# One decoder step on one core: squares of attention's outputs taken by ScalarE from PSUM, turned key pages copied by VectorE, and the waits for the last key stores moved later

**Trace summary.** How to read it: one execution, slowest core, us unless ns; L and a number is a source line. 1 busy time by engine, 2 the same in 40 slices (tenths; PEclk the granted TensorE clock), 3 DMA queues, 4 the chain that set the end, 5 groups by cost and what they waited for, 6 DMA issues and landing times. The chain is left out here.

```text
span 1097.4 us, 18447 instructions
## 1 busy us (share of the span) xinstructions
PE 1046.6 (95%) x5674; PEld 849.1 (77%) x5675; DVE 680.6 (62%) x1322; ACT 523.1 (48%) x887; POOL 285.4 (26%) x681
## 2 busy tenths in 40 slices
PE   7999999999899998999978899999999999999994
PEld 5877878889577775788767788888888888887862
DVE  4548476441488847476657746654667698675658
ACT  4333243333478837322222435644465678565534
POOL 0632746820225250000000113322232323132100
PEclk9999999999899999999998999999999999999998
DMA  7231232204660154833333679667869799988454
GB/s 247 67 89 45 64 116 60 78 6 124 225 236 1 39 180 136 294 116 116 117 105 125 236 258 291 219 187 233 299 233 337 255 338 382 405 282 295 135 183 162
DMA packets 54166, 200.64 MB, mean 183 GB/s; under 512 B 12402, under 2 KB 18290, under 8 KB 47954
## 3 DMA queue, kind: packets, MB, share of 16 engines
q1 hardware_dynamic: 43298, 137.46, 35.4%
q0 software_dynamic: 7200, 26.43, 10.1%
q10 hardware_dynamic: 3600, 35.92, 8.3%
HBM read 163.49 MB, written 36.29 MB: 182 GB/s over the span
## 5 line engine op out<-in xcount | busy, mean ns | idle before, releaser
L2315 DVE TENSOR_TENSOR wlo<-raw,whi 128x1024 fp32r<-128x1024 f32 x192 | 221.7, 1220 | 43.1 <-ACT whi L2195 41.1
L2195 ACT ACTIVATE whi<-raw 128x1024 fp32r<-128x1024 f32 x184 | 179.4, 1049 | 30.8 <-PE psGU L2098 19.7
L2096 PE MATMUL psGU<-whi,exs 128*128 128x512 f32 x400 | 158.3, 396 | 4.2 <-DVE exs L2320 2.9
L2098 PE MATMUL psGU<-whi,exs 128*128 128x512 f32 x400 | 156.2, 390 | 0.0
L2097 PE MATMUL psGU<-wlo,exs 128*128 128x512 f32 x400 | 155.7, 389 | 0.0
L2096 PEld LDWEIGHTS psGU<-whi,exs 128*128 128x128 f32 x400 | 75.3, 188 | 19.8 <-issue 4.9
L2098 PEld LDWEIGHTS psGU<-whi,exs 128*128 128x128 f32 x400 | 75.1, 188 | 16.1
L2097 PEld LDWEIGHTS psGU<-wlo,exs 128*128 128x128 f32 x400 | 75.2, 188 | 15.1
L2047 POOL DMA_INDIRECT acc<-eyb,idxs x24 | 40.3, 1678 | 170.1 <-ACT eyb L2213 170.1
L2096 PE MATMUL psY<-whi,ehs 128*128 128x512 f32 x200 | 80.2, 401 | 0.2 <-DVE ehs L2371 0.2
L2098 PE MATMUL psY<-whi,ehs 128*128 128x512 f32 x200 | 78.3, 391 | 0.0
(11 more groups left out here) (465 smaller groups left out, 2224.0 us busy)
## 6 DMA issues: line engine op xcount, KB each, us to landing
raw<-in_moe_w_gate SPq DMA_DIRECT2D x16, 2048.0 KB, 9.7
raw<-in_moe_w_up SPq DMA_DIRECT2D x16, 2048.0 KB, 11.0
raw<-in_moe_w_down ACTq DMA_DIRECT2D x16, 2048.0 KB, 9.9
early<-in_w_in SPq DMA_DIRECT2D x27, 256.0 KB, 3.5
stg<-in_x_prompt SPq DMA_DIRECT2D x8, 512.0 KB, 4.1
kc<-in_cache_k SPq DMA_DIRECT2D x16, 256.0 KB, 5.7
mr<-in_w_out SPq DMA_DIRECT2D x8, 512.0 KB, 3.3
raw<-in_x_prompt SPq DMA_DIRECT2D x8, 512.0 KB, 5.1
```

Source lines behind the costliest of these rows:

```text
L2096: pe.matmul(out, hi, w_hi, start=(k == 0), stop=False)
L2098: last = pe.matmul(out, lo, w_hi, start=False, stop=(k == steps - 1))
L2195: nc.scalar.activation(whi[:, at], s.raw[:, at], ACT.Copy).then_inc(hi_made[i], 1)
L2315: nc.vector.tensor_tensor(wlo[:, at], s.raw[:, at], whi[:, at].bitcast(F32), ALU.subtract) \
```

**Starting point.**

| what | value |
| --- | --- |
| median time | 1100.76 us |
| the profiled execution: its time / its span | 1099.18 us / 1097.4 us |
| TensorE, VectorE, ScalarE, GpSimd busy over the span | 95%, 62%, 48%, 26% |
| attention's 32 steps | about 284 to 395 us of the span |
| busy in 340 to 360 us: TensorE, VectorE, ScalarE, GpSimd | 19.78, 18.18, 17.30, 11.69 us |
| granted TensorE clock in 280 to 290, 290 to 300, 300 to 400 us | 0.73, 0.93, 1.00 |
| in 286 to 426 us: ScalarE's 24 copies of key pages | 10.6 us, 450 ns each |
| there: ScalarE's 32 copies of outputs, 128x128 | 8.4 us, 262 ns each |
| there: ScalarE's 62 reads of the accumulator, 128x1 | 11.7 us, 190 ns each |
| there: GpSimd's squares and sums, 96 instructions on three lines | 25.5 + 9.3 + 2.3 us |

**Reference program.**

```python
h   = x @ w_in                       # columns [u_ssm | q | k | v]
# differential attention, 4 heads, causal, ALiBi bias
w   = softmax(q1 k1' * 64**-0.5 + bias) - lam * softmax(q2 k2' * 64**-0.5 + bias)
a   = w @ v                          # prompt: own keys; samples: gathered cache pages, then own keys
a   = a * rsqrt(mean(a * a, -1) + 1e-5) * subln_g * (1 - lam_init)   # over each head's 128 columns
s   = S5 scan of u, GELU, GLU
x   = LayerNorm(alpha * x + concat(a, s) @ w_out)
x   = LayerNorm(alpha * x + MoE(x))  # 16 experts, group-limited top-2
```

**Change tried.** The end of `project_scan` no longer waits for the last three stores; SyncE waits for them in `attend`, ahead of the loads of the key pages, and the filler matmuls are 2 instead of 6. ScalarE squares each output out of PSUM with an accumulated sum right behind its copy; GpSimd's squares are gone. VectorE copies the key pages of step n-2 in iteration n, behind the bias of step n+2, once step n-2 has been squared. Two of the last four value pages are loaded by SyncE instead of ScalarE.

```diff
--- before.py
+++ after.py
@@ -106,11 +106,12 @@
         Ex = [[maps[:, 4 + 2 * k + j, :] for j in range(2)] for k in range(2)]
         w = [s.raw[:, SHARE_AT + k * SEQ:SHARE_AT + (k + 1) * SEQ] for k in range(2)]
         wT = [s.raw[:, SHARE_AT + 2 * SEQ:SHARE_AT + 3 * SEQ], sb("wT1", [P, SEQ])]
+        s.kc = sb("kc", [P, NB_DEC * NPG, W])
         nm = sb("nm", [P, len(steps), 2])
         l1 = sb("l1", [P, len(steps)])
         rl1 = sb("rl1", [P, len(steps)])
         cf = sb("cf", [P, len(steps)])
-        sq = s.early[:, N + SEQ:N + SEQ + 3 * P].rearrange("p (b v) -> p b v", b=3)
+        sq = s.early[:, N + SEQ:N + SEQ + P]
         psS = [c.enter_context(nc.psum_tensor(f"psS{k}", [P, SEQ], F32)) for k in range(2)]
         psT = c.enter_context(nc.psum_tensor("psT", [P, SEQ], F32))
         psO = [c.enter_context(nc.psum_tensor(f"psO{k}", [P, 512], F32)) for k in range(2)]
@@ -167,6 +168,8 @@
                 for h in range(H):
                     if h == 2:
                         sp.wait_ge(tab_in, 16)
+                        for j in range(4):
+                            sp.wait_ge(s.sent[j], s.all_sent[j])
                         load_pages(sp, io, s, "cache_k", lambda n: s.kc[:, n, :], k_in)
                     if h > 0:
                         sp.dma_start(s.qT[h], s.qd[:, h, :]).then_inc(q_in[h], 16)
@@ -221,6 +224,7 @@
                 h, i = steps[n]
                 if n >= 2:
                     pe.wait_ge(out_kept, n - 1)
+                    pe.wait_ge(squared, n - 1)
                     if pages_of(n - 2):
                         pe.wait_ge(pages_kept, pages_before(n - 1))
                 if n == PAGE_STEP:
@@ -274,7 +278,7 @@
                         pe.wait_ge(vs_in, 16)
                         pe.wait_ge(m["v_early"], 16 * 8)
                     else:
-                        pe.wait_ge(out_kept, LAST)
+                        pe.wait_ge(squared, LAST)
                     for h in both:
                         pe.matmul(spO[h], new[h][0:NS, :], s.v[0:NS, QB, h * P:(h + 1) * P], start=True, stop=False)
                     for b in range(NB_DEC):
@@ -331,14 +335,10 @@
                             last = nc.gpsimd.tensor_copy(own_columns(s.qm, r, h, e, j), new[:, e, :, :])
                 last.then_inc(zeroed, 1)
                 pool.wait_ge(zeroed, 3)
-                done = Chain(pool, squared)
                 for h in range(H):
                     if h == H - 1:
                         pool.wait_ge(scored, 2 * LAST)
                         nc.gpsimd.memset(own[3], 0.0).then_inc(m["zeroed"], 1)
-                    pool.wait_ge(out_kept, QB * (h + 1))
-                    for a in range(0, QB, 3):
-                        square_rows(nc, done, s, sq, a, min(a + 3, QB), h)
                     if h == 1:
                         pool.wait_ge(scored, 2 * 2 * QB)
                         nc.gpsimd.memset(own[0], 0.0).then_inc(m["zeroed"], 1)
@@ -376,6 +376,19 @@
                     nc.vector.scalar_tensor_tensor(w[n % 2][:, 0:nk], Ex[n % 2][1][:, 0:nk], cf[:, n:n + 1],
                                                    Ex[n % 2][0][:, 0:nk], ALU.mult, ALU.add).then_inc(mixed, 1)
 
+                def keep_pages(n):
+                    dve.wait_ge(squared, n + 1)
+                    runs = pages_of(n)
+                    while runs:
+                        hp, page = runs[0]
+                        m = sum(x == hp for x, _ in runs)
+                        at = P * (1 + len(pages_of(n)) - len(runs))
+                        last = nc.vector.tensor_copy(s.kc[:, page:page + m, hp * P:(hp + 1) * P],
+                                                    psO[n % 2][:, at:at + m * P].rearrange("p (b c) -> p b c", b=m))
+                        runs = runs[m:]
+                        if not runs:
+                            last.then_inc(pages_kept, 1)
+
                 def s_bias(h):
                     dve.wait_ge(m["scored"], h + 1)
                     if h >= 2:
@@ -414,11 +427,14 @@
                     mix(n)
                     if n + 2 < LAST:
                         add_bias(n + 2)
+                    if n >= 2 and pages_of(n - 2):
+                        keep_pages(n - 2)
                     if n == LAST - 2:
                         dve.wait_ge(m["consts_in"], 48)
                         nc.vector.scalar_tensor_tensor(sg[:, :], sel[:, 1:2], s.nlam[:, 0:1], sel[:, 0:1],
                                                        ALU.mult, ALU.add).then_inc(m["sg_ready"], 1)
                         s_bias(0)
+                keep_pages(LAST - 2)
                 dve.wait_ge(m["sg_ready"], 1)
                 s_scale(0)
                 s_bias(1)
@@ -463,16 +479,10 @@
                     h, i = steps[n]
                     act.wait_ge(summed, n + 1)
                     nc.scalar.activation(s.o[:, i, h * P:(h + 1) * P], psO[n % 2][:, 0:P], ACT.Copy).then_inc(out_kept, 1)
-                    runs = pages_of(n)
-                    while runs:
-                        hp, page = runs[0]
-                        m = sum(x == hp for x, _ in runs)
-                        at = P * (1 + len(pages_of(n)) - len(runs))
-                        last = nc.scalar.activation(s.kc[:, page:page + m, hp * P:(hp + 1) * P],
-                                                    psO[n % 2][:, at:at + m * P].rearrange("p (b c) -> p b c", b=m), ACT.Copy)
-                        runs = runs[m:]
-                        if not runs:
-                            last.then_inc(pages_kept, 1)
+                    if n >= 1:
+                        act.wait_ge(squared, n)
+                    nc.scalar.activation(sq, psO[n % 2][:, 0:P], ACT.Square,
+                                         accum_out=s.ss[:, i, h:h + 1]).then_inc(squared, 1)
 
                 def s_exp(h):
                     act.wait_ge(m["negated"], h + 1)
@@ -492,9 +502,8 @@
                 keep_out(LAST - 2)
                 keep_out(LAST - 1)
                 act.wait_ge(mixed, LAST)
-                load_pages(act, io, s, "cache_v", v_page, m["v_late2"], V_SPLIT, V_SPLIT + 2)
                 s_exp(1)
-                load_pages(act, io, s, "cache_v", v_page, m["v_late2"], V_SPLIT + 2, NB_DEC * NPG)
+                load_pages(act, io, s, "cache_v", v_page, m["v_late2"], V_SPLIT, NB_DEC * NPG)
                 s_exp(2)
                 s_exp(3)
                 for h in range(H):
@@ -505,18 +514,7 @@
                                          accum_out=s.ss[0:NS, QB, h:h + 1]).then_inc(m["squared"], 1)
 
 
-def square_rows(nc, done, s, sq, a, b, h):
-
-    o, sq = s.o[:, a:b, h * P:(h + 1) * P], sq[:, 0:b - a, :]
-    done(nc.gpsimd.tensor_tensor(sq, o, o, ALU.mult))
-    n = P // 2
-    while n > 1:
-        done(nc.gpsimd.tensor_tensor(sq[:, :, 0:n], sq[:, :, 0:n], sq[:, :, n:2 * n], ALU.add))
-        n //= 2
-    done(nc.gpsimd.tensor_tensor(s.ss[:, a:b, h:h + 1], sq[:, :, 0:1], sq[:, :, 1:2], ALU.add))
-
-
-V_SPLIT = 12
+V_SPLIT = 14
 
 
 def load_pages(sp, io, s, cache, dst, done, first=0, end=NB_DEC * NPG):
@@ -653,7 +651,7 @@
         (xt_made, xt_high, xt_kept, w_free, w_high, w_split, tile_made, a_kept, id_in, lm_in, lm_sum, lm_exp, lam_seq) = (
             sem(n) for n in "xt_made xt_high xt_kept w_free w_high w_split tile_made a_kept id_in lm_in lm_sum lm_exp "
                             "lam_seq".split())
-        sent = [sem(f"stg_sent{i}") for i in range(4)]
+        sent = s.sent
         qp_in = [sem(f"qp_in{i}") for i in range(2)]
         early_in = sem("early_in")
         (par_in, e_ready, h_in, us_in, g_sent, out_sent, seq, cseq, dts, angles, exps, absd, sines, zeroed,
@@ -778,7 +776,8 @@
                 sp.wait_ge(out_sent, 32)
                 sp.wait_ge(early_in, 32)
                 for j in range(4):
-                    sp.wait_ge(sent[j], sum(loads_of(z) for z in range(j, len(staged), 4)))
+                    sp.wait_ge(sent[j], sum(loads_of(z) for z in range(j, len(staged) - 3, 4)))
+                s.all_sent = [sum(loads_of(z) for z in range(j, len(staged), 4)) for j in range(4)]
 
             @block.tensor
             def _(pe):
@@ -919,7 +918,7 @@
                     if i in at_B:
                         chunk_ends(at_B.index(i))
                 pe.wait_ge(gelued, 4 * NQ)
-                keep_busy(pe, s, bank[4][:, 0:2 * P], 6)
+                keep_busy(pe, s, bank[4][:, 0:2 * P], 2)
 
             @block.gpsimd
             def _(pool):
@@ -2522,6 +2521,8 @@
         s.gd = nc.dram_tensor("gd", [W, L, NC], F32).ap()
         s.nlam = sb("nlam", [P, 1])
         with ExitStack() as w:
+            gather_sem = semaphores(nc, w)
+            s.sent = [gather_sem(f"stg_sent{i}") for i in range(4)]
             with ExitStack() as m:
                 sm = lambda n, sh, dt=F32: m.enter_context(nc.sbuf_tensor(n, sh, dt))
                 s.ks = sm("ks", [P, H, L * NC])
@@ -2543,7 +2544,6 @@
                 mix(nc, io, s)
```

(2 more changed lines are left out.)

**After the run.** The kernel now needs 3.4% more time.

The changed kernel takes 1138.78 us (median of 4 runs, 1137.19 to 1139.41) against 1101.1 us before (4 runs); the ratio is 1.0342 with a 95% interval of 1.0315 to 1.0369. The profiled execution took 1137.19 us, and its span is 1135.4 us against 1097.4: 38.0 us more.

The account below looks back on a forecast made before the run. The loop through VectorE, TensorE and ScalarE was taken to bound attention's steps. 1100.8 + 38 for the waits - 3 for the two ends = 1136 us, plus 1 or 2 for a lower clock: 1137 us, range 1122 to 1151.

Parts of the forecast that it names:

- one wait: In attention's steps, VectorE's page copy waits for the square behind both exponentials of step n+2, so parallel work runs in sequence.
- the mix 2.2 us later behind its bias: In the step shown, square and three-page copy (0.5 us) come first; VectorE's mix starts at about 349.5 instead of 347.30.
- The wait's net price: In attention's steps: 2.2 us later less some 0.4 us taken back, 1.8 us for each of 21 iterations, 38 us.
- given back: Some 0.4 us of each step's delay is recovered where VectorE had waited for scores anyway or ScalarE ran late.
- ScalarE's load: Hardly moves in attention: 24 copies of 0.45 us go, 32 squares of about 0.4 us come.
- The two ends: Before and behind attention's steps, waits and load issue removed from the path: together -3 us.
- The start: From the last key store, sent at 280.11 to 280.6, the stage's end waited until 283.74; about 2.3 us goes.
- the end: Behind the steps, 1.5 us of ScalarE's 2.09 us issuing loads ahead of an exponential goes; about 1 us comes back.
- the 1 us that was to come back: Behind the steps, VectorE's last page copy waits for a square, which returns about 1 us of the gain.
- a lower clock: TensorE's longer pauses bring a lower granted clock, adding 1 or 2 us to the kernel.
- GpSimd's squares: In attention, GpSimd's squares ran off the path; no size given.

**Why the prediction was right.**

The forecast was 1137 us, 1122 to 1151, and slower; measured were 1138.78 us, 3.4% more than before. The main cause is one wait. VectorE was given the copy of the key pages between the bias of one step and the mix of the next. That copy waits for the output's square, and ScalarE makes the square only after both exponentials of the bias just added. In the trace VectorE stands idle ahead of these copies for 43.0 us, 21 times. With the copy moved behind the next mix and all work left on its engine, the kernel took 1103.12 us; with ScalarE keeping and squaring the output ahead of the exponentials instead, 1106.67 us. The mechanism was forecast as it came. The number fits it partly by luck, and some of the small terms were off.

- **The wait follows the exponentials and not the square.** Forecast from one step: the mix 2.2 us later behind its bias. A step of the same shapes shows 2.27 us. With the copies alone moved to VectorE and the squares left on GpSimd, the wait was 37.7 us and the kernel took 1135.73 us; the square's own share is 4.9 us by the 32 steps of one execution of each.
- **The wait's net price was forecast as 1.8 us for each of 21 iterations, 38 us.** The 32 steps took 36.45 us more. For the step that the forecast was made from this is right in both parts: 2.27 us of delay, 1.80 us net. That the one step stood for all is luck. The wait is followed by a mix 20 times and not 21, the net price of a step runs from 0.24 to 3.10 us, and the mean happens to be 1.84. In the mean, both parts of the term were too small and offset each other: the delay is 2.07 us of waiting and 0.48 of copy, about 2.5 us instead of 2.2, and given back are 0.7 us instead of 0.4. Most of the giving back is seen where the forecast put it: VectorE's waits for scores fell from 19.3 to 8.7 us, 0.5 us for each of these mixes. Up to another 0.1 us is that VectorE's mixes and the small instruction ahead of each ran shorter, 33.3 us in sum instead of 35.5, which the forecast did not have.
- **ScalarE's load was said to hardly move.** It was busy for 83.52 us of the 32 steps before and for 83.10 after. With the pages put back on ScalarE and the squares kept there, the kernel took 1100.09 us, not to be told from the 1100.73 us before, and the 32 steps took 111.7 us against 112.0.
- **The two ends were forecast at -3 us and gave -3.15 us, in other shares.** The start gave 1.72 us instead of 2.3; the end gave 1.43 us instead of 0.5. At the end the exponential that had stood behind the loads stands ahead of them, and starts 0.68 us behind the last output's copy instead of 2.37. The step that failed is the 1 us that was to come back because the last page copy waits for a square: that square was done 1.0 us ahead of the last output's copy, and nothing came back. In the kernel with the copies on VectorE and the old loads the end grew from 19.7 to 22.0 us, but the page copy is not seen in that: the last exponential of this stretch starts 7.5 us behind the last output's copy in both kernels. What grew lies behind it: TensorE waited 1.17 us for value pages instead of 0.34, and its granted clock in 6 us of the last matmuls was 0.72 instead of 1.00. All this is read from one execution of each kernel.
- **One or two us were allowed for a lower clock.** TensorE pauses more (busy 28.12 us of the 40 in 340 to 380 us, where it was 39.78), and its granted clock there fell from 1.00 to 0.88. What that costs is seen in two steps of the changed kernel with a mix of 128x256, the first at a granted clock of 0.50, which is 1.2 GHz, the second at 1.00, which is 2.4 GHz:

```profile
341.38 0.48 DVE L376 SCALAR_TENSOR_TENSOR raw<-maps,cf 128x256 f32<-128x256 f32 x1
341.92 0.69 PE L220 MATMUL psT<-identz,raw 128*128 128x128 f32 x2 [0.38 <-DVE raw L376]
342.65 0.38 ACT L475 ACTIVATE raw<-psT 128x256 f32<-128x256 f32 x1 [2.22 <-PE psT L220]
...
425.13 0.48 DVE L376 SCALAR_TENSOR_TENSOR raw<-maps,cf 128x256 f32<-128x256 f32 x1
425.67 0.44 PE L220 MATMUL psT<-identz,raw 128*128 128x128 f32 x2 [0.60 <-DVE raw L376]
426.14 0.38 ACT L475 ACTIVATE raw<-psT 128x256 f32<-128x256 f32 x1 [1.96 <-PE psT L220]
```

From the mix to the copy of the turned weights it is 1.27 us at the low clock and 1.01 at the full one: 0.26 us for such a step. The clock is a consequence of the pauses, since it was back at 1.00 in 340 to 380 us once the copies stood one mix later; what it costs over all steps no run isolates.

GpSimd's squares were rightly counted as off the path: its 37.1 us of squares and sums ended at 406.4 us, ahead of the next stage at 415.4. The forecast said nothing of what they did to VectorE, which is the last section's.

Why the copy waits for the square at all, when it reads other columns: both lie in one PSUM bank. The Trainium skill, "PSUM — Partial Sum Buffer", section "PSUM bank collisions raise a hardware error", has two engines on one bank and the same partitions at once as an error, two reads included. No run here shows that, as none lets them overlap; by that rule the wait can't be dropped while pages and output share a bank. Its place in the order can be changed, and that is what the kernels with 1103.12 and 1106.67 us do.

**What to carry to other kernels.**

When work moves from one engine to another, write down both engines' orders side by side and follow the new wait back: if it ends at something that itself needs the instruction just issued, overlap turns into a sequence, whatever the loads are. Here, with 12 us of copies on VectorE, the kernel was 38 us longer than before with the copies ahead of the mix and 2.4 us longer with them one mix later. An estimate from one step (what stands between the release and the next instruction, less what is given back) gave that step's net price, 1.8 us; the other steps cost between 0.24 and 3.10 us, so take a narrow, a middle and a wide step before multiplying. The sum of the engines' busy time would have shown little, since it moved by 7.7 us on VectorE and by none on ScalarE.

**What the runs showed of the hardware that was not expected.**

Beside GpSimd's squares, VectorE's instructions with two SBUF inputs ran longer. In the kernel before, at one step, in its timeline:

```profile
350.57 1.89 POOL L514 TENSOR_TENSOR early<-early 128x192 f32<-128x192 f32 x3
350.59 0.59 DVE L371 SCALAR_TENSOR_TENSOR cf<-rl,nlam,l 128x1 f32<-128x1 f32 x1
351.21 1.10 DVE L376 SCALAR_TENSOR_TENSOR raw<-maps,cf 128x640 f32<-128x640 f32 x1
```

The small instruction took 0.59 us there; its median is 220 ns, and in the changed kernel none of the 32 is longer than 221 ns (in the other kernels without these squares the longest are 220 to 257 ns). The four mixes of 640 keys, in the kernel before and in the changed one, with their mean in ns behind the busy time:

```profile
L376 DVE SCALAR_TENSOR_TENSOR raw<-maps,cf 128x640 f32<-128x640 f32 x4 | 3.9, 977 | 0.1
```

```profile
L376 DVE SCALAR_TENSOR_TENSOR raw<-maps,cf 128x640 f32<-128x640 f32 x4 | 3.5, 885 | 0.1
```

The means of all 32 mixes are 866 ns before and 820 after; they are 851 with the page copies moved alone and the squares left on GpSimd, and 818 to 819 in the three other kernels without GpSimd's squares. That is 1.5 us over 32 mixes. The Trainium skill, "SBUF — State Buffer", section "Who interferes with whom", says that a VectorE instruction with two SBUF inputs contends with a GpSimd instruction that reads SBUF. The trace agrees: both lengthened instructions take two SBUF tensors, and GpSimd's squares read SBUF.

The times spread more from run to run than the first three had shown: the kernel before took between 1096.56 and 1105.81 us in 25 runs. The 3 us of the two ends are in the traces, but these runs' times can't confirm them.
